# Modulation weights as plain float32 stationary tiles, and a re-ordered opening

### Which function is being tuned?

```python
s_lat = jax.nn.silu(c)[:, None, :]
s_ctx = jax.nn.silu(c_ctx)[None, None, :]
mod_l = jnp.split(s_lat @ w_mod[i] + b_mod[i], 6, axis=-1)
mod_c = jnp.split(s_ctx @ w_mod[i] + b_mod[i], 6, axis=-1)
h_lat = modulate(rms_norm(x_lat, norm1_g[i]), mod_l[0], mod_l[1])
h_ctx = modulate(rms_norm(x_ctx, norm1_g[i]), mod_c[0], mod_c[1])
```

### What does the change do?

The modulation weights are no longer split: each block is waited for as it arrives, and its 128x128 tiles are the stationary operand of plain float32 matmuls, whose moving operand is the two vectors (128x2). The result lies in columns at once, so the row copy and the turning matmuls go. The look-ahead of the feeding functions skips such plain blocks, and the buffers of the high halves are counted over split blocks alone. In the opening, x is loaded ahead of the weight blocks, only the first 130 columns of the constants are loaded, VectorE adds up the squares of the latent norm, and the context norm is moved into chunks q0 to q3, with its load. The small decay computations move one chunk later. The diff, cut to its core:

```diff
+MOD_CHUNKS = ({c: 4 + c for c in range(8)}, {})
+FIRST = 130
...
+    def feed_until(self, group, ahead):
+        b = self.block_of.get(group, 0)
+        for _ in range(ahead):
+            b += 1
+            while b in self.plain:
+                b += 1
+        return min(b, self.nblk - 1)
+    def hi_free(self, b):
+        i = self.place_of[b]
+        return self.pe.at("used", self.split[i - NHI]) if i >= NHI else None
     def act_feed(self, *group, ahead=1):
-        act, pe = self.act, self.pe
-        last = min(self.block_of.get(group, 0) + ahead, self.nblk - 1)
+        act = self.act
+        last = self.feed_until(group, ahead)
         while act.fed <= last:
             b = act.fed
-            act.wait_ge(self.arrived(b))
-            if b >= NHI:
-                act.wait_ge(pe.at("used", b - NHI))
-            act.cp(self.whi[:, b % NHI, :], self.raw[self.slot(b)]).then_inc(act("whi", b), 1)
             act.fed += 1
+            if b in self.plain:
+                continue
+            act.wait_ge(self.arrived(b), self.hi_free(b))
+            act.cp(self.whi[:, self.place_of[b] % NHI, :], self.raw[self.slot(b)]).then_inc(act("whi", b), 1)
     def dve_feed(self, *group, ahead=1):
         act, dve = self.act, self.dve
-        last = min(self.block_of.get(group, 0) + ahead, self.nblk - 1)
+        last = self.feed_until(group, ahead)
         while dve.fed <= last:
             b = dve.fed
+            dve.fed += 1
+            if b in self.plain:
+                continue
             dve.wait_ge(self.arrived(b), act.at("whi", b))
-            hi = self.whi[:, b % NHI, :].bitcast(F32)
+            hi = self.whi[:, self.place_of[b] % NHI, :].bitcast(F32)
             dve.tt(self.wlo[self.slot(b)], self.raw[self.slot(b)], hi, ALU.subtract).then_inc(dve("wlo", b), 1)
-            dve.fed += 1
+    def next_block(self):
+        if self.blk >= 0:
+            self.pe.mark("used", self.blk)
+        self.blk += 1
+        self.off, self.skip = self.skip, 0
     def take(self, key, n):
-        pe = self.pe
-        if self.off + n > BL:
-            if self.blk >= 0:
-                pe.mark("used", self.blk)
-            self.blk += 1
-            self.off = 0
-            pe.wait_ge(self.act.at("whi", self.blk), self.dve.at("wlo", self.blk))
-        hi = self.whi[:, self.blk % NHI, self.off:self.off + n]
+        if self.off + n > BL or self.blk in self.plain:
+            self.next_block()
+            self.place_of[self.blk] = len(self.split)
+            self.split.append(self.blk)
+            self.pe.wait_ge(self.act.at("whi", self.blk), self.dve.at("wlo", self.blk))
+        hi = self.whi[:, self.place_of[self.blk] % NHI, self.off:self.off + n]
         lo = self.wlo[self.slot(self.blk)][:, self.off:self.off + n]
         self.plan.append((self.blk, self.off, key, n))
         self.off += n
         return hi, lo
+    def take_plain(self, key, n):
+        if self.off + n > BL or self.blk not in self.plain:
+            self.next_block()
+            self.plain.add(self.blk)
+            self.pe.wait_ge(self.arrived(self.blk))
+        w = self.raw[self.slot(self.blk)][:, self.off:self.off + n]
+        self.plan.append((self.blk, self.off, key, n))
+        self.off += n
+        return w
...
-        pe.wait_ge(self.act.at("shi"), self.dve.at("slo"))
+        pe.wait_ge(self.dve.at("svec"))
         for k in ks:
-            hi, lo = self.take(self.mod_key(g, k), 512)
-            pe.mm(b[0:4, :], self.shl[:, k, :], hi, k == 0, False)
-            pe.mm(b[0:4, :], self.shl[:, k, :], lo, False, k == 7)
+            w = self.take_plain(self.mod_key(g, k), 512)
+            for c in range(4):
+                pe.mm(b[:, 2 * c:2 * c + 2], w[:, c * 128:c * 128 + 128], self.svec[:, k, :], k == 0 and c == 0, k == 7, skip=True)
         if ks[-1] == 7:
             pe.mark("mod", g)
             self.block_of["mod", g] = self.blk
-    def pe_mod_turn(self, g, rows):
-        pe = self.pe
-        b = self.ps.take(pe, "modt", g)
-        pe.wait_ge(self.act.at("mrow", g), self.loaded("consts"))
-        for c in range(4):
-            pe.mm(b[:, 2 * c:2 * c + 2], rows[(g,)][:, c * 128:c * 128 + 128], self.con("both2")[0:4, :])
-        pe.mark("modt", g)
-        pe.also(rows.name, g)
-    def act_mod(self, g, rows):
-        act = self.act
-        self.act_feed("mod", g, ahead=2)
-        row = rows.take(act, g)
-        act.wait_ge(self.pe.at("mod", g))
-        act.cp(row, self.ps["mod", g][0:4, :]).then_inc(act("mrow", g), 1)
-        act.also("ps", "mod", g)
...
+            self.skip = 512 if g == 11 else 0
     def dve_mod(self, g):
         dve = self.dve
-        dve.wait_ge(self.pe.at("modt", g))
-        v = self.ps["modt", g][:, 0:8].rearrange("p (c v) -> p c v", v=2)
+        dve.wait_ge(self.pe.at("mod", g))
+        v = self.ps["mod", g][:, 0:8].rearrange("p (c v) -> p c v", v=2)
         dve.tt(self.modv[:, 4 * g:4 * g + 4, :], v, bcl(self.vec("b_mod")[:, 4 * g:4 * g + 4], 2), ALU.add).then_inc(dve("modv", g), 1)
-        dve.also("ps", "modt", g)
+        dve.also("ps", "mod", g)
     def pe_start(self):
         K, pe = self, self.pe
-        lat, ctx = ("lat",), ("ctx",)
+        lat = ("lat",)
         K.pe_mod(2)
+        pe.wait_ge(K.loaded("first"))
+        K.pe_sums(lat, [K.HSQ[:, 0, :]], 4, lambda k: K.dve.at("sqs", 7))
         K.pe_mod(3, range(4))
-        K.pe_mod_turn(2, K.mrow)
+        K.pe_spread(lat, 4)
         K.pe_mod(3, range(4, 8))
-        pe.wait_ge(K.loaded("consts"))
-        K.pe_sums(lat, [K.HSQ[:, k, :] for k in range(0, 8, 2)], 4, lambda k: K.pool.at("sq2", *lat, k))
-        K.pe_mod(0, range(4))
-        K.pe_mod_turn(3, K.mrow)
-        K.pe_spread(lat, 4)
-        K.pe_mod(0, range(4, 8))
-        K.pe_sums(ctx, [K.CSQ[:, k, :] for k in range(0, 8, 2)], 2, lambda k: K.pool.at("sq2", *ctx, k))
-        K.pe_mod(1, range(4))
-        K.pe_mod_turn(0, K.mrow)
-        K.pe_spread(ctx, 2)
-        K.pe_mod(1, range(4, 8))
-        K.pe_mod_turn(1, K.mrow)
+        K.pe_mod(0)
+        K.pe_mod(1)
         pe.mark("end", "norm1")
     def act_start(self):
...
         o = K.vcols["c"][0]
         cc = K.VEC[:, o:o + 16].rearrange("p (v k) -> p k v", v=2)
         act.a(K.svec, cc, ACT.Sigmoid).then_inc(act("ssig"), 1)
-        act.wait_ge(K.dve.at("svec"))
-        act.cp(K.shl[:, :, 0:2], K.svec).then_inc(act("shi"), 1)
-        lat, ctx = ("lat",), ("ctx",)
-        K.act_feed("mod", 2)
+        lat = ("lat",)
         K.act_all_squares(lat, [K.HSQ[:, k, :] for k in ks8], [K.x[:, k, :] for k in ks8], K.loaded("x"))
-        K.act_mod(2, K.mrow)
-        K.act_all_squares(ctx, [K.CSQ[:, k, :] for k in ks8], [K.CT[:, k, :] for k in ks8], K.loaded("ctx"))
-        K.act_mod(3, K.mrow)
-        K.act_mod(0, K.mrow)
-        K.act_feed("mod", 1, ahead=0)
         K.act_shift(lat, range(4), K.x, K.HHI, 0)
-        K.act_mod(1, K.mrow)
+        K.act_feed("c", 0, "q", 0, ahead=0)
         K.act_shift(lat, range(4, 8), K.x, K.HHI, 0)
         act.mark("end", "norm1")
...
         cc = K.VEC[:, o:o + 16].rearrange("p (v k) -> p k v", v=2)
         dve.wait_ge(K.act.at("ssig"))
         dve.tt(K.svec, K.svec, cc, ALU.mult).then_inc(dve("svec"), 1)
-        dve.wait_ge(K.act.at("shi"), dve.at("svec"))
-        dve.tt(K.shl[:, :, 2:4], K.svec, K.shl[:, :, 0:2].bitcast(F32), ALU.subtract).then_inc(dve("slo"), 1)
-        lat, ctx = ("lat",), ("ctx",)
-        K.dve_feed("mod", 2, ahead=2)
-        K.dve_feed("mod", 3, ahead=0)
+        lat = ("lat",)
+        for k in range(1, 8):
+            dve.wait_ge(K.act.at("sq", *lat, k), K.act.at("sq", *lat, 0), dve.at("sqs", k - 1) if k > 1 else None)
+            dve.tt(K.HSQ[:, 0, :], K.HSQ[:, 0, :], K.HSQ[:, k, :], ALU.add).then_inc(dve("sqs", k), 1)
+        K.dve_root(lat, 4, 1.0 / 1024)
         K.dve_mod(2)
-        K.dve_feed("mod", 3, ahead=2)
-        K.dve_root(lat, 4, 1.0 / 1024)
-        K.dve_feed("mod", 0, ahead=0)
         K.dve_mod(3)
         dve.wait_ge(dve.at("modv", 2), dve.at("modv", 3))
         for v in range(2):
             dve.stt(K.gain[:, v, :], K.modv[:, 8:16, v], 1.0, ALU.add, K.vec("n1"), ALU.mult).then_inc(dve("gain", v), 1)
-        K.dve_feed("mod", 0, ahead=2)
         K.dve_scale(lat, K.x, 512, 0)
-        K.dve_root(ctx, 2, 1.0 / 1024)
-        K.dve_feed("mod", 1, ahead=0)
         K.dve_mod(0)
         K.dve_shift(lat, range(4), K.x, K.HLO, K.HHI, 0)
-        K.dve_feed("mod", 1, ahead=2)
         K.dve_mod(1)
+        K.dve_feed("c", 0, "q", 0, ahead=0)
         K.dve_shift(lat, range(4, 8), K.x, K.HLO, K.HHI, 0)
-        K.dve_scale(ctx, K.CT, 256, 1)
         dve.mark("end", "norm1")
...
-        for tag, sq, nt in ((("lat",), K.HSQ, 4), (("ctx",), K.CSQ, 2)):
-            K.pool_pairs(tag, [sq[:, k, :] for k in ks8])
-            pool.wait_ge(K.loaded("consts"))
-            K.pool_root(tag, nt)
+        pool.wait_ge(K.loaded("first"))
+        K.pool_root(("lat",), 4)
...
```

(101 more changed lines are left out.)

### What does the profiler show before the change?

The page is one execution under the profiler, slowest core; times in us unless marked ns, Lnnn a source line. Parts: engine busy times, 40 slices in busy tenths (PEclk is TensorE's granted clock), DMA queues, the critical chain, the costliest instruction groups (busy, mean ns, idle before and its releaser), DMA issues.

```text
span 3798.2 us, 59716 instructions
## 1 busy us (share of the span) xinstructions
PE 3626.4 (95%) x25058; PEld 2920.6 (77%) x25058; DVE 1927.2 (51%) x2901; ACT 1525.7 (40%) x2602; POOL 862.4 (23%) x847
## 2 busy tenths in 40 slices
PE   6999899999999999989999999999999899999999
PEld 3679779878887667768887888875778688878887
DVE  5666566655355656653344443446565523454343
ACT  5534333333233456643234322234664522343222
POOL 1123323312020324431101111113354211002020
PEclk7999999999999999999999999999999999999999
DMA  6310120133232111112333223220211132322232
GB/s 245 124 45 3 36 55 4 41 102 99 95 100 83 45 56 57 62 39 84 100 100 100 95 94 100 94 72 23 78 62 62 40 98 97 118 82 94 95 99 89
DMA packets 81970, 300.79 MB, mean 79 GB/s; under 512 B 8872, under 2 KB 10024, under 8 KB 81064
## 3 DMA queue, kind: packets, MB, share of 16 engines
q1 hardware_dynamic: 80672, 294.90, 23.4%
q10 hardware_dynamic: 1032, 2.10, 0.5%
HBM read 292.76 MB, written 4.19 MB: 78 GB/s over the span
## 4 chain that ended last, share of the span: by engine, by line
PE 72%; DVE 11%; ACT 6%; issue 5%; POOL 4%; DMA 1%; SPq 0%; DVEq 0%; POOLq 0%; ACTq 0%
PE ps L208 71%; DVE ac L247 2%; DVE wlo L239 2%; DVE he L247 1%; ACT whi L227 1%; PE ps L213 1%; DVE hc L2532 1%; ACT ha L227 1%; POOL p L243 1%; ACT L227 1%; DVE ha L239 1%; DVE ws L247 1%; ACT sg L227 1%; ACT wp L228 1%; DVE sml L2000 1%
## 5 line engine op out<-in xcount | busy, mean ns | idle before, releaser
L239 DVE TENSOR_TENSOR wlo<-wraw,whi 128x1024 fp32r<-128x1024 f32 x537 | 691.5, 1293 | 732.5 <-ACT whi L227 731.7
L208 PE MATMUL ps<-hh,whi 128*128 128x512 f32 x1856 | 737.5, 397 | 7.6 <-ACT p L228 1.9
L208 PE MATMUL ps<-hh,wlo 128*128 128x512 f32 x1856 | 728.7, 393 | 0.0
L208 PE MATMUL ps<-hl,whi 128*128 128x512 f32 x1856 | 728.4, 392 | 0.0
L227 ACT ACTIVATE whi<-wraw 128x1024 fp32r<-128x1024 f32 x537 | 559.6, 1050 | 209.5 <-PE ps L208 169.7
L208 PEld LDWEIGHTS ps<-hh,whi 128*128 128x128 f32 x1856 | 352.1, 190 | 92.1 <-ACT hh L227 6.5
L208 PEld LDWEIGHTS ps<-hh,wlo 128*128 128x128 f32 x1856 | 351.8, 190 | 74.6
L208 PEld LDWEIGHTS ps<-hl,whi 128*128 128x128 f32 x1856 | 352.0, 190 | 71.6
L208 PE MATMUL ps<-u,u 64*64 64x64 f32 (+1 forms) x6016 | 222.1, 225 | 16.5 <-DVE u L239 9.7
L208 PEld LDWEIGHTS ps<-u,u 64*64 64x64 f32 x6016 | 202.7, 134 | 34.7 <-DVE u L239 13.4
L208 PE MATMUL ps<-gh,wlo 128*128 128x512 f32 x528 | 205.4, 389 | 0.0
(11 more groups left out here) (416 smaller groups left out, 6873.4 us busy)
## 6 DMA issues: line engine op xcount, KB each, us to landing
wraw<-weights SPq DMA_DIRECT2D x537, 512.0 KB, 3.3
x<-xT SPq DMA_DIRECT2D x1, 2048.0 KB, 11.9
bias_lines<-ln ACTq DMA_DIRECT2D x1, 2048.0 KB
x<-xT SPq DMA_DIRECT2D x4, 512.0 KB, 5.3
xmf<-memT SPq DMA_DIRECT2D x2, 1024.0 KB, 5.4
out<-x SPq DMA_DIRECT2D x4, 512.0 KB, 2.6
bias<-bias_lines SPq DMA_DIRECT2D x1, 1536.0 KB, 8.0
con<-consts SPq DMA_DIRECT2D x1, 1379.0 KB, 16.6
```

Of the source, the lines that this page charges most:

```text
L208: self.last, self.open = self.e.matmul(out, lhsT, rhs, start=start, stop=stop, skip_group_check=skip), True
L239: return self.e.tensor_tensor(out, a, b, op)
```

### What were the times without the change?

| what | before |
|---|---|
| time, median of 3 runs | 3801.59 us (3801.27 to 3805.49) |
| span of the profiled execution | 3798.2 us |
| TensorE (PE) busy | 3626.4 us, 95% |
| VectorE (DVE) busy | 1927.2 us, 51% |
| ScalarE (ACT) busy | 1525.7 us, 40% |
| GpSimd (POOL) busy | 862.4 us, 23% |
| weight blocks | 537 of 512 KB |

### Did it help?

The kernel now needs 1.4% more time.

The changed kernel takes 3858.49 us (median of 4 runs, 3854.49 to 3860.59) against 3803.54 us before (3801.27 to 3806.14). The ratio is 1.0145, with a 95% interval of 1.0131 to 1.0160: about 55 us slower.

A forecast was written before the change was run, and what follows sets the result against it. TensorE was taken to set the pace of the chunks most of the time. Saving 20 us in the opening, losing 9 in the chunks and perhaps gaining 2 from the clock gave 13 us less: 3789 us, range 3772 to 3806.

The forecast's parts named there:

- the old form at 4.7 us: Modulation group before: 16 matmuls of 512 columns, 3.7 us, plus four turning matmuls, about 1.0 us.
- TensorE sets the pace of the chunks for most of the time: Chunks, after the first matmul on hhi at 62.4 us: TensorE is the limit, with holes waiting for split weight blocks.
- 32 matmuls at 0.21 us, 6.8 us a group: Modulation group after: 32 plain float32 matmuls priced from the csq sums, about 2 us more TensorE time per group.
- The clock of such work was 0.94, so I expect no throttling: Modulation matmuls: clock read from the hsq sums, 0.94, taken to mean the new matmuls cause no throttling.
- The opening ends at 42 us: Opening: four groups of 6.8 us, sums and spread reach 39 us, 42 with a little low clock; gain about 20 us.
- The start near 9 us: Opening: x first, then blocks at 1.2 us each, put the first modulation matmul near 9 us.
- Net loss of 9 us in the chunks: Chunks: eight groups add 16 us, context sums and spread 2 us; filled holes give back an estimated 9 us.
- The way to the other side: All twelve groups: two-column matmuls leave the clock at half, 13.6 us each, adding 80 us; slower outcome given 0.14.

### Why was the prediction wrong?

The main cause of the 55 us: in the modulation matmuls, with 128x128 float32 weights and two moving columns, TensorE ran mostly at 1.2 GHz, although it was busy all the time. In the opening it did so from the first group to the last, as its weight loads of 0.333 us tell. In the chunks, of which each of the first eight has a projection and a group of modulation columns behind it, the clock fell within the group and came back only within the projection behind: in one group it was 0.99 for the first 3.6 us and 0.50 for the other 6.7 us, and 0.50 again for the first 5.2 us of the projection. A group cost 11.4 us on average (136.8 us for twelve) where 6.8 us was forecast; the forecast put the old form at 4.7 us. With nothing changed but the moving columns, 64 instead of 2, all weight loads of the groups in the chunks took 0.19 us (in the changed kernel 0.19 to 0.34 us), a group 7.1 us instead of 10, the stretch from the first projection to the scan 198.6 us instead of 236.8, and the kernel 3818.9 us instead of 3858.5. For the chunks this shows the cause. For the opening the cause is shown less fully: its loads took 0.333 us in both kernels, the duration that goes with 0.50 elsewhere, and they came to 0.19 us only in part when 64 columns and unused wide matmuls ahead were put together.

The kernel before showed the beginning of this. Windows of its trace over 32 records of sums with 128x128 float32 weights and one moving column, and over the matmuls of 512 columns right behind them (length, busy us of PE, PEld, DVE, ACT and POOL, granted clock, DMA share, GB/s):

```profile
33.94:37.40 3.46, 3.46 (x32) 3.46 (x30) 1.16 (x1) 0.59 (x1) 0.00 (x0) 0.96 0.35 137
37.70:40.20 2.50, 2.50 (x7) 0.70 (x8) 1.27 (x2) 1.59 (x2) 2.01 (x2) 0.50 0.55 149
```

Step by step:

- "TensorE sets the pace of the chunks for most of the time": right. Between the first projection and the scan it had 61.5 us more to do (232.9 us busy against 171.5), of which 49.3 us showed in the length of that stretch and the rest filled idle time.
- "32 matmuls at 0.21 us, 6.8 us a group": right as the price at the full clock, a little low. With 64 moving columns, at the full clock, a group took 7.06 us.
- "The clock of such work was 0.94, so I expect no throttling": this is the step that failed. The sums on which it rested were 32 records in 3.9 us between matmuls of 512 columns; a group is 64 such records, and the opening has 256 with little between. The average also hid that the clock right behind these sums was 0.50, in the kernel before. In the changed kernel the granted clock over a whole group of the chunks was about 0.7, and in the changed kernel with wide matmuls put ahead of the opening it was 0.50 from 20 to 60 us. Against the forecast this is (11.4 - 6.8) x 12 = 55 us.
- A term that was not in the sum at all: the projection behind a group starts at the half level. The one behind the first group took 7.5 us against 5.6 us with 64 columns. If all eight lose about 2 us, it is 16 us, an estimate from this one pair. With the 55 us it makes 71 us; the forecast of 3789 us was missed by 69.5 us.
- "The opening ends at 42 us": it ended at 71.2 us. The start near 9 us was 11.6 us in truth, which is small. Four groups took 13.7 us each instead of 6.8, about 28 us. TensorE had stood idle until the first block landed, and its loads took 0.333 us all through the opening. When seven unused wide matmuls filled part of that idle time and 64 columns were used, the first projection came at 53.9 us in the profiled run.
- "Net loss of 9 us in the chunks", as 18 us more work for TensorE and 9 us of its waits given back: measured 49.3 us, as 61.5 us more and 12.2 us back. With 64 columns, nearly all at the full clock, the chunks took 198.6 us against 187.5 before: 17.2 us more work and 6.1 us back, a loss of 11 us, close to the forecast. The mechanism was right at that clock, with the part given back put too high by a third.
- The way to the other side was named with its price, 13.6 us a group and a kernel near 3870 us, in a forecast that gave 0.14 to any slowing. It is what happened. In the opening the price was right (13.7 us measured); in the chunks each group ran its first part at the full level, so that it took 10 us.

The re-ordering of the opening was not the loss. With the plain modulation alone, in the old order, the kernel took 3868.3 us; the full change took 3858.5 us.

The Trainium skill, page "TensorE: Matmul & The Clock Gate", section "Part 1: The HAM clock gate (the "warmup" mystery)", says that "the default state is throttled, and activity releases the throttle". The trace agrees with the first half: the first modulation matmuls, after 11.5 us of idling, took 0.215 us a record. With the second half it agrees for the matmuls of a projection, in which the clock came back (0.50 for 5.2 us, then 1.00). It does not for the modulation: TensorE was busy without a gap from 20 to 50 us of the changed opening, and its weight loads still took 0.333 us. Where the page and the measurement differ, the measurement decides, and here being busy was not enough.

What would make the change a gain was not found. With 64 columns and unused wide matmuls ahead of the opening, mostly at the full clock, it is about even with the kernel before (3807.1 us, ratio 1.0018, 0.9996 to 1.0039).

### What carries over to other kernels?

Swapping a matrix-vector product to weights as the stationary operand turns wide matmuls into weight loads with next to nothing to stream. Count it at the half clock unless a trace shows the same work, for as long as it is to last, at the full one; and add the slow start of the matmuls that come behind it. A price taken from a short burst between wide matmuls is a price at the clock that they left, not its own; look at the clock right behind the burst, too. Work taken from VectorE and ScalarE (49.5 and 53.1 us here) was worth only the idle time that it spared TensorE in the chunks. That was 16.0 us before, and about 6 us of it went in the variant with 64 columns, near the full clock. The 12 us that went in the changed kernel are in part TensorE's own slowness, which gave the others time.

### What did the runs show of the hardware that was not expected?

- The granted clock in the rows is 1.00 for 0 to 70 us of the changed kernel, while the weight loads took 0.333 us as at 0.50 elsewhere. Of the kernels with the new modulation, only the variants with wide matmuls ahead, whose records have a change of the clock early on, show 0.50 there, with the same 48 or 49 records in 10 us. In these traces a clock of 1.00 ahead of the first change says nothing; the length of a known instruction does.
- With 64 columns the weight loads of all groups in the chunks took 0.19 us, and the clock was at 1.00; between the groups it fell once, in the sums with one moving column (0.50 from 101 to 103.6 us), as it had behind the same kind of sums in the kernel before. But in the opening, with the same 64 columns, the loads stayed at 0.333 us for 58 us without wide matmuls ahead; with them the clock fell within the first group and rose again between 30 and 40 us. Why is open, and so is at how many columns a group begins to hold the clock: only 2 and 64 were run.
- The ten runs with 64 columns alone lie in two clumps some 18 us apart with nothing changed. The profiled one, of the slower clump, had the whole opening at the half clock. With wide matmuls ahead, where the clock rose midway, the first projection came 17.3 us earlier (53.9 against 71.2 us), so the faster clump may be runs in which the clock rose in the opening; no profile of such a run shows it. The median of these runs is therefore less sharp than their number suggests.
